# A decoder layer's input x read by partition in one queue with the weights, unread products while weights load, and another split of the last tiles

**Profile.** One profiled execution on the slowest core, in us unless ns is written; L12 is line 12 of the kernel. 1 busy time (PEld: TensorE's weight loads), 2 busy tenths in 40 slices (PEclk: granted clock), 3 DMA queues, 4 the chain that ended last, 5 costly groups with the idle time before them and its releaser, 6 DMA issues.

```text
span 845.2 us, 12938 instructions; the slowest of 8 cores (838.9 to 845.2 us)
## 1 busy us (share of the span) xinstructions
PE 776.4 (92%) x4278; PEld 395.6 (47%) x4360; DVE 445.7 (53%) x746; ACT 222.2 (26%) x391; POOL 323.0 (38%) x333
## 2 busy tenths in 40 slices
PE   0378998999999999999999999999999999999994
PEld 0344454555544545544554444444444444444672
DVE  0037445677588775557468853322113431278867
ACT  1021255345443455622531100011110001112320
POOL 4002223774565473312245500123230026546754
PEclk9679999999999999999999999999999999999998
DMA  8999996943201391258879930136362019875213
GB/s 169 175 156 207 161 235 116 203 92 76 70 26 54 122 132 68 72 92 109 105 95 153 152 51 0 57 69 100 51 100 25 1 28 153 104 90 110 92 76 124
DMA packets 108959, 85.98 MB, mean 102 GB/s; under 512 B 79712, under 2 KB 95328, under 8 KB 108896
## 3 DMA queue, kind: packets, MB, share of 16 engines
q0 software_dynamic: 94640, 39.33, 40.3%
q1 hardware_dynamic: 14256, 45.83, 16.9%
HBM read 116.08 MB, written 8.39 MB: 147 GB/s over the span
## 4 chain that ended last, share of the span: by engine, by line
PE 85%; DMA 5%; DVE 3%; issue 3%; POOL 2%; another core or an unknown queue 1%; ACT 0%; DVEq 0%; POOLq 0%; ACTq 0%
PE ps L644 35%; PE ps L671 18%; PE ps L386 9%; PE ps L395 8%; DMA arena<-w_in 5%; PE ps L464 5%; PE ps L403 3%; PE ps L471 2%; PE ps L378 1%; PE ps L504 1%; PE ps L530 1%; DVE arena L954 0%; PE ps L570 0%; PE ps L536 0%
## 5 line engine op out<-in xcount | busy, mean ns | idle before, releaser
L644 PE MATMUL ps<-arena 128*128 128x512 bf16 (+1 forms) x1492 | 307.3, 363 | 1.5
L644 PEld LDWEIGHTS ps<-arena 128*128 128x128 bf16 x1520 | 148.6, 98 | 155.6 <-issue 0.3
L671 PE MATMUL ps<-arena 128*128 128x512 bf16 x685 | 153.1, 379 | 2.5 <-DVE arena L1079 1.5
L1079 DVE TENSOR_TENSOR arena<-ps,arena 128x512 bf16<-128x512 f32 (+1 forms) x95 | 61.7, 651 | 163.8 <-PE ps L644 149.1
L830 ACT ACTIVATE arena<-ps 128x512 f32<-128x512 f32 (+1 forms) x95 | 53.3, 564 | 307.8 <-PE ps L644 307.8
L671 PEld LDWEIGHTS ps<-arena 128*128 128x128 bf16 x704 | 68.8, 98 | 83.3 <-issue 1.8
L386 PE MATMUL ps<-arena 128*128 128x512 bf16 x374 | 88.3, 383 | 6.2 <-DMA arena<-w_in 3.7
L1294 POOL TENSOR_TENSOR arena<-arena 128x1024 bf16<-128x1024 f32 x22 | 52.1, 2369 | 99.4 <-PE ps L671 99.2
L1229 POOL DMA_DIRECT2D arena<-w_gate x37 | 34.5, 933 | 141.6 <-PE ps L644 136.1
L395 PE MATMUL ps<-arena 128*128 128x512 bf16 x368 | 85.1, 379 | 0.9
L1125 DVE TENSOR_TENSOR arena<-ps,arena 128x512 f32<-128x512 f32 x64 | 43.5, 689 | 36.8 <-PE ps L671 36.7
(11 more groups left out here) (89 smaller groups left out, 804.4 us busy)
## 6 DMA issues: line engine op xcount, KB each, us to landing
arena<-x SPq DMA_DIRECT2D x32, 512.0 KB, 6.3
arena<-w_down SPq DMA_DIRECT2D x22, 512.0 KB, 4.2
arena<-w_gate POOLq DMA_DIRECT2D x37, 256.0 KB, 4.5
arena<-w_up POOLq DMA_DIRECT2D x37, 256.0 KB, 5.2
arena<-ada_w POOLq DMA_DIRECT2D x8, 1024.0 KB, 11.7
arena<-w_in POOLq DMA_DIRECT2D x7, 1024.0 KB, 67.8
out<-arena SPq DMA_DIRECT2D x14, 512.0 KB, 2.7
arena<-ada_w POOLq DMA_DIRECT2D x2, 2048.0 KB, 33.2
```

What stands on the lines that cost most here:

```text
L644: ins = e.matmul(ps[pb + gu][:, 0:ncol], lhsT=wgu[w][:, gu, kc, :], rhs=h2T[b][:, kc, cs], start=(kc == 0), stop=(kc == 7))
L671: ins = e.matmul(ps[pb + half], lhsT=aT[:, tb, fi, t * 128:(t + 1) * 128], rhs=wd_s[:, fi, half * 512:(half + 1) * 512], start=(fi == 0), ...
L1079: e.tensor_tensor(out=aT[:, b, fi, cs], in0=ps[2 * (k % 2) + 1][:, 0:ncol], in1=sgate[k % 4][:, 0:ncol], op=ALU.mult).then_inc(s["dve_a"], 1)
```

**Old kernel.**

| what | us |
|---|---|
| median of 3 executions | 840.73 (840.55 to 841.18) |
| the profiled execution | 846.71 |
| its span on the slowest core | 845.2 (cores: 838.9 to 845.2) |
| TensorE busy | 776.4 (92%) |
| VectorE / GpSimd / ScalarE busy | 445.7 / 323.0 / 222.2 |

**Task.**

```python
mod = sc @ ada_w[layer] + ada_b[layer]              # sc = silu(c), six vectors of 1024
h = x * (1.0 + scale_m) + shift_m                   # x: 2048 x 1024
mix = _hybrid_mixer(h, w_in[layer], conv_w[layer], w_out[layer])
x = _layernorm(DN_ALPHA * x + gate_m * mix, ln1_g[layer], ln1_b[layer])
h = x * (1.0 + scale_f) + shift_f
ff = _swiglu(h, w_gate[layer], w_up[layer], w_down[layer])
x = _layernorm(DN_ALPHA * x + gate_f * ff, ln2_g[layer], ln2_b[layer])
```

**Modification.** The host lays out ada_w, w_in, w_gate with w_up, and x so that what one partition receives in one transfer is contiguous; x comes by channel on the partitions, so its 128 transposes go, and ScalarE and VectorE modulate it from SBUF. The first two blocks of x stand in GpSimd's queue between the weights. The first modulation weights come in four transfers, and after the third and the fourth TensorE runs 16 and 8 products that nobody reads. The convolution's fillers in steps 4 to 8 are spread anew. The last tile but one is finished by ScalarE and GpSimd, not by VectorE.

```diff
-ADA_FIRST = [1, 0]
+ADA_FIRST = [2, 3, 0, 1]
...
-        F[n] = [[c[0]] + x(2, 4 * n - 8, 4 * n - 7), x(2, 4 * n - 7, 4 * n - 5), [c[1]] + x(2, 4 * n - 5, 4 * n - 4), ada(n - 1) + [c[2]]]
-    for n in (4, 5, 6, 7):
-        c = conv(4 + n)
-        F[n] = [[c[0]], [], [c[1]] + ada(n - 1), [c[2]]]
-    F[7][3] += x(3, 0, 2)
-    F[8] = [x(3, 2, 4), x(3, 4, 6), x(3, 6, 8) + ada(7), [("c1", 12)]]
+        F[n] = [[c[0]] + x(2, 4 * n - 8, 4 * n - 7), ada(n - 1) + x(2, 4 * n - 7, 4 * n - 5), [c[1]] + x(2, 4 * n - 5, 4 * n - 4), [c[2]]]
+    c = conv(8) + conv(9) + conv(10) + conv(11)
+    F[4] = [[c[0]], [], [c[1]] + ada(3), []]
+    F[5] = [[c[2]], [], [c[3]] + ada(4), [c[4]]]
+    F[6] = [[c[5]], [], [c[6]] + ada(5), []]
+    F[7] = [[c[7]], [], [c[8]] + ada(6), [c[9]]]
+    F[8] = [[c[10]] + x(3, 0, 2), x(3, 2, 4), [c[11]] + ada(7), [("c1", 12)]]
+    F[8][2] = [c[11]] + x(3, 4, 8) + ada(7)
...
 # TensorE
-            for dc in range(7):
-                x_group(dc, dc + 1)
             e.wait_ge(s["act_sc"], 1)
-            for i, blk in enumerate(ADA_FIRST):
+            for i in range(4):
                 e.wait_ge(d_ada[2 + i], 16)
-                for half in range(2):
-                    mod_columns(adab[i][:, :, half * 512:(half + 1) * 512], 0, VEC_COL[2 * blk + half])
+                mod_columns(adab[i], (4, 4, 5, 6)[i], (0, 4, 0, 0)[i])
+                if i >= 2:
+                    idle_products((16, 8)[i - 2])
...
+            def idle_products(count):
+                for _ in range(count):
+                    e.matmul(ps[7], lhsT=adab[0][:, 6, 0:128], rhs=adab[0][:, 7, :], start=True, stop=True)
...
-            for dc in range(8):
...
-                x_group(dc, dc)
...
 # ScalarE
-                elif p[0] == "dn" and p[1] == 2 and 1 <= p[2] < NT - 1:
+                elif p[0] == "dn" and p[1] == 2 and 1 <= p[2]:
                     x2_norm(p[2] - 1)
...
 # VectorE
-            for n in (NT - 2, NT - 1):
-                for half in range(2):
-                    finish_half(n, half)
+            for half in range(2):
+                finish_half(half)
...
 # GpSimd
-            for i, blk in enumerate(ADA_FIRST):
-                e.dma_start(out=adab[i], in_=adaw_v[:, :, blk * 1024:(blk + 1) * 1024]).then_inc(d_ada[2 + i], 16)
-            for j in range(7):
-                e.dma_start(out=win[:, j, :, :], in_=win_v[:, :, j * 512:(j + 1) * 512]).then_inc(d_win[j], 16)
+            for i in range(2):
+                ada_load(adab[i], d_ada[2 + i], ADA_FIRST[i])
+            x_load(0)
+            for i in range(2, 4):
+                ada_load(adab[i], d_ada[2 + i], ADA_FIRST[i])
+            e.dma_start(out=win[:, 0, 0:4, :], in_=win_d[:, 0, 0:4, :]).then_inc(d_win[0], 16)
+            e.dma_start(out=win[:, 0, 4:8, :], in_=win_d[:, 0, 4:8, :]).then_inc(s["d_win0b"], 16)
+            for j in range(1, 4):
+                win_load(j)
+            e.wait_ge(s["act_h"], 4)
+            e.wait_ge(s["dve_h"], 4)
+            x_load(1)
+            for j in range(4, 7):
+                win_load(j)
...
-                e.dma_start(out=wgu[w][:, 0, :, :], in_=wg_v[:, :, fc * 128:(fc + 1) * 128]).then_inc(d_wgu[w], 16)
-                e.dma_start(out=wgu[w][:, 1, :, :], in_=wu_v[:, :, fc * 128:(fc + 1) * 128]).then_inc(d_wgu[w], 16)
+                e.dma_start(out=wgu[w], in_=wgu_d[fc, :, :, :, :]).then_inc(d_wgu[w], 16)
...
                     n = p[2]
+                    if n == NT - 1:
+                        affine_x2(n - 1)
                     rstd_row(n, l2[n % 2], s["dve_mv2"], s["pl_ve2"], s["pl_rstd2"], s["act_x2"])
...
 # host
+        ada_w_l=f(np.asarray(ada_w[0]).reshape(8, 128, 12, 512).transpose(1, 2, 0, 3)),
+        w_in_l=f(np.asarray(w_in[0]).reshape(8, 128, 7, 512).transpose(1, 2, 0, 3)),
+        w_gu_l=f(np.stack([np.asarray(w_gate[0]), np.asarray(w_up[0])]).reshape(2, 8, 128, NFC, 128).transpose(3, 2, 0, 1, 4)),
+        m["x_l"] = f(np.asarray(x[b]).reshape(S // 512, 512, 8, 128).transpose(0, 3, 2, 1))
```

More of the change, by code:

```diff
@@ L96, in filler_banks @@
 def filler_banks(items):
-    B = {("x", 16 + dc): dc % 4 for dc in range(8)}
-    B.update({("x", 24 + dc): dc for dc in range(4)})
-    B["c1", 4] = 0
+    B = {("c1", 4): 0}
     B.update({("h2", g): (2, 3, 2, 3, 0, 1, 2, 3)[g] for g in range(8)})
@@ L188, in build @@
     c_d = din("c_l", [128, 8])
-    adaw_d = din("ada_w", [D, 6 * D])
-    adabT_d = din("ada_bT", [128, 48])
+    adaw_d = din("ada_w_l", [128, 12, 8, 512])
+    xT_d = din("x_l", [NB, 128, 8, 512])
+    cst_d = din("consts", [128, 216])
     adabg_d = din("ada_bg", [2, D])
-    win_d = din("w_in", [D, NIN])
-    convw_d = din("convw_l", [128, 12])
+    win_d = din("w_in_l", [128, 7, 8, 512])
     wout_d = din("w_out", [D, D])
@@ L196, in build @@
     ln1b_d = din("ln1_b", [1, D])
[L197 to L200, removed]
+    wgu_d = din("w_gu_l", [NFC, 128, 2, 8, 128])
     wd_d = din("w_down", [DFF, D])
@@ L223, in build @@
     identb = A.alloc([128], BF16)
[L224 to L227, removed]
+    cst = A.alloc([216], F32)
+    maskT = cst[:, 0:128]
+    gL4, vdec, eps4 = cst[:, 128:132], cst[:, 132:136], cst[:, 136:140]
+    convw = cst[:, 140:152].rearrange("p (a b) -> p a b", a=4)
+    abT = cst[:, 152:200]
+    lnT = cst[:, 200:216]
     halo = A.alloc([4, 2], F32)
@@ L258, in build @@
     X0 = A.off
-    xblk = A.alloc([4, D], F32)
+    xblk = A.alloc([8, 512], F32)
     H0 = A.off
@@ L295, in build @@
     wgu += [A.alloc([2, 8, 128], BF16, at=X0 + 4096 * i) for i in range(3)]
-    adab = [A.alloc([8, 1024], BF16, at=at) for at in (Y0 + 8192, Y0 - 16384)]
+    adab = [A.alloc([8, 512], BF16, at=at) for at in (Y0 + 8192, Y0 + 16384, Y0 - 16384, Y0 - 8192)]
     adal = [A.alloc([8, 512], BF16, at=at) for at in (G0, Y0 - 8192)]
@@ L310, in build @@
     names = (
[L312 removed]
[1 row of a table added]
         "d_xt0 d_xt1 d_wgu0 d_wgu1 d_wgu2 d_wgu3 d_wgu4 d_wgu5 d_wgu6 d_out0 d_out1 d_out2 d_out3 d_wd0 d_wd1 "
[L314 to L316 removed]
[1 row of a table added]
+        "pe_ada pe_qk pe_vg pe_c1 pe_c2 pe_c3 pe_trqk pe_S pe_r pe_T pe_try pe_out pe_h2 pe_gu pe_dn "
         "act_sc act_h act_v act_sg act_yT act_cs act_qkT act_u16 act_rn act_x1 act_h2 act_si act_x2 "
@@ L326, in build @@
         s = {k: st.enter_context(nc.semaphore(k)) for k in names}
-        d_ada = [s["d_ada%d" % i] for i in range(4)]
+        d_ada = [s["d_ada%d" % i] for i in range(6)]
+        d_x = [s["d_x0"], s["d_x1"]]
         d_win = [s["d_win%d" % i] for i in range(7)]
@@ L336, in build @@
         FILL = fillers()
-        ITEMS = [it for n in range(NIT) for place in FILL[n] for it in place]
+        ITEMS = [it for n in range(NIT) for place in FILL[n] for it in place if it[0] != "x"]
         BANK = filler_banks(ITEMS)
@@ L360, in wcount @@
         def wcount(li):
-            return 32 * (li // NW + 1 if li < len(LOADS) - 3 else 1)
+            return 16 * (li // NW + 1 if li < len(LOADS) - 3 else 1)
         def pair(p):
@@ L374, in mod_columns @@
                 ins.then_inc(s["pe_ada"], 1)
[L376 to L379, removed]
             def proj_conv(j, i, bk):
@@ L405, in proj_first @@
                 return ins
-            e.wait_ge(s["d_idf"], 16)
-            e.wait_ge(s["d_x"], 64)
-            for dc in range(7):
-                x_group(dc, dc + 1)
+            def idle_products(count):
+                for _ in range(count):
+                    e.matmul(ps[7], lhsT=adab[0][:, 6, 0:128], rhs=adab[0][:, 7, :], start=True, stop=True)
             e.wait_ge(s["act_sc"], 1)
-            for i, blk in enumerate(ADA_FIRST):
+            for i in range(4):
                 e.wait_ge(d_ada[2 + i], 16)
-                for half in range(2):
-                    mod_columns(adab[i][:, :, half * 512:(half + 1) * 512], 0, VEC_COL[2 * blk + half])
[L417 to L423, removed]
+                mod_columns(adab[i], (4, 4, 5, 6)[i], (0, 4, 0, 0)[i])
+                if i >= 2:
+                    idle_products((16, 8)[i - 2])
+            for half in range(2):
+                e.wait_ge((d_win[0], s["d_win0b"])[half], 16)
+                e.wait_ge(s["act_h"], 2 * half + 2)
+                e.wait_ge(s["dve_h"], 2 * half + 2)
+                for cc in range(4):
+                    for kc in range(4 * half, 4 * half + 4):
+                        ins = e.matmul(ps[cc], lhsT=win[:, 0, kc, cc * 128:(cc + 1) * 128], rhs=hT[0][:, kc, :],
+                                       start=(kc == 0), stop=(kc == 7))
+                    if half == 1:
+                        ins.then_inc(s["pe_c1"], 1)
             e.wait_ge(d_win[1], 16)
@@ L474, in fill @@
             def fill(it):
+                if it[0] == "x":
+                    return
                 bk = ring(it)
                 left(PREV[it])
[L477 to L482, removed]
+                if it == ("c1", 4):
+                    e.wait_ge(s["dve_yc"], 1)
+                if it == ("c2", 4):
```

(111 more changed lines are left out.)

29 lines of the change are left out of this document (1 added, 28 removed), and 2 rows, old and new, of the table names.

**Outcome.** New time over old: 0.9917, so faster.

The kernel takes 833.7 us (median of 833.43, 833.65 and 834.66; the 833.5 further down is that of the first two alone) beside 840.9 us before: a ratio of 0.9917, 95% interval 0.9897 to 0.9936, some 7 us less. Two executions of 935 and 961 us, in which the cores of one die ran at a lower granted clock than the others, are left out.

The account below looks back on a forecast made before the run. The prediction took the start to be bound by transfers and the rest by TensorE. Its sum was 840.7 - 10 (start) - 3.5 (64 transposes) + 0.5 (end) = 828 us, range 818 to 836 us.

Parts of the forecast that it names:

- More bytes per microsecond with pieces of 16 KB: Start's transfers: if 16 KB pieces give a tenth more, gate products start at 89 us and about 15 us survive.
- A gain of 10 us at the start, with TensorE keeping up: Start, ahead of the gate products: TensorE, without 32 transposes of 3.66 us and waits around them, keeps up; 10 us taken.
- The later modulation load would pace the steps: Later modulation load: held TensorE until 130.91 us, now comes at 124 us, so 5 to 7 us survive at old rate.
- The unread products count nothing: Start: they raise the clock early and save about 1.5 us, but c2 waits for its weights anyway; nothing counted.
- 64 transposes off the steps, 3.5 us: Remaining 64 transposes: removal frees 7.3 us of TensorE, but they filled waits and convolution products move; 3.5 us kept.
- The end, 0.5 us lost: End: another GpSimd addition delays the last tile's rstd; VectorE loses half of its 2.73 us but starts later; 0.5 us lost.

**Why the prediction was right, and where it was off.**

The time, forecast as 828 us, was 833.7 us, inside the range of 818 to 836 us, and the direction was right. On a middle core the gain is 6.0 us at the start, up to the first retention step, and 4.8 us in the retention steps 2 to 8; 2.0 us were lost at the end.

The main cause that a run of its own shows is the TensorE time of the transposes that left the retention steps: with 64 unread transposes put back into steps 2, 3 and 8, this stretch took 5.2 us more, all that it had gained. At the start, part of the cause is that weights read in long pieces per partition arrive sooner. With ada_w and w_in alone read from their old layout, and everything else of the change kept, step 1 began at 101.7 us in the median core, beside 99.0 and 99.3 us in two runs with long pieces on that chip: some 2.5 of the 6.0 us. No run separates the rest of the start's gain (the new order of the queue, the first w_in block in two halves, x without transposes).

The long pieces also keep the new order from costing more than it brings. Without them the kernel took 850.2 us where the kernel before took 843.3 us on the same chip, because later modulation weights came too late. What they would bring in the old order is not shown.

**More bytes per microsecond with pieces of 16 KB: right, a little less than a tenth.** I allowed for a tenth more. The slowest cores of the two kernels read 31.6 MB in the first 100 us beside 29.3 MB, 8% more. On one chip, in the new order, long pieces made 30.8 MB and the old layout 29.2 MB, 5%. The Trainium skill, "DMA: Bandwidth & Descriptors", section Specifications, puts the smallest transfer for full rate at 512 B. The pieces of before lie above that (2 or 4 KB read), and still fewer bytes came; the measurement decides.

**A gain of 10 us at the start, with TensorE keeping up: the step that failed.** I had 15 us for a tenth more bytes, with the gate products at 89 us, and took 10; 6.0 us came, and the gate products started at 97.5 us on the middle core. The rate was near; what failed is the sentence that TensorE, freed of 32 transposes of 3.66 us and of the waits around them, would keep up. From the second w_in block on, at 51.9 us, no product ahead of the gate products waits for a transfer on that core. The products between take some 40 us at full clock (64 and 64 in 14.0 us each, 32 in 7.1 us, 24 in 5.3 us), so about 92 us was the earliest there; this is an estimate from these rows. TensorE did not reach it either. The transposes had only hidden that VectorE, which modulates half of the second block of x, came to it behind four rotary pairs. TensorE stood for 2.9 us on a middle core, and the clock fell, so that 20 products took 6.16 us instead of 4.48 us. That is 4.6 us, as much as the transposes and the wait behind them had cost (3.66 and 0.92 us). With VectorE's half moved ahead of the third rotary pair, this wait was gone and the clock stayed at full speed, step 1 began 4.6 to 4.9 us earlier than in two runs without that move on the same chip, and the kernel took 0.9849 of the time before instead of 0.9917: about 5 us that lay in this one place. The block's data were there: ScalarE began on the same block at 70.3 us, VectorE at 74.3 us.

**The later modulation load would pace the steps: wrong row.** A row of the profile before said that its products waited for a transfer until 130.9 us. That was core 0 of the profiled execution, 5 us behind the other seven; on the middle core the same products began at 126.5 us and waited for nothing. In the new kernel they begin at 115.8 us and wait for nothing either. The term was true only for short pieces: with the old layout in the new order, 3.0 to 8.5 us of such waits came at the first of these loads, and 4 to 5 us more at a later one on four of the eight.

**The unread products count nothing: right.** The 16 and 8 products that nobody reads, run while weights load, take the first 32 convolution products from 8.5 to 10 us down to 7.07 us, and TensorE then waits 1.7 to 2.4 us for the next weights. Without them the ratio was 0.9907, with them 0.9917.

**64 transposes off the steps, 3.5 us: right in kind, too small.** They freed 5.2 us by the run that put them back, of 7.3 us of TensorE time; so 2.1 us lay in waits, where I had taken 3.8 us for waits and for the moved convolution products.

**The end, 0.5 us lost: right in kind, too small.** GpSimd adds once more there, and VectorE finishes half as much. From the last down products to the end of the span it took 19.0 to 19.1 us on every core where the middle core took 17.1 us before, and with the old end put back it took 17.1 us again. GpSimd's second addition delayed the last tile's rstd as forecast (by 2.3 us on the middle core, counted from the last down products), and VectorE's last operation ends 1.0 us later. The addition also slowed VectorE: its two operations that centre the last tile took 3.10 us beside it, 1.43 us without it. That agrees with the Trainium skill, "SBUF — State Buffer", section Who interferes with whom: a VectorE instruction with two inputs in SBUF and a GpSimd instruction that reads SBUF exclude each other. The second microsecond lies between the last addition and the end of the program, where SyncE's queue stood 1.3 us in its closing wait instead of 0.2 us; why is not known. My sum had neither the slowed VectorE nor this wait.

**From core to chip.** The sum on the middle core is 6.0 + 4.8 + 0.7 - 2.0 = 9.5 us; the metric got about 7. The last core ended 1.7 to 3.3 us behind the median core in the three executions of the new kernel, and 0.4 to 1.9 us in those of the kernel before on two other chips. It is late already when step 1 begins: in five of the six profiled executions with long pieces the core that begins step 1 last also ends last, and in the sixth it is the core 0.35 us ahead of it. Two cores of the new kernel lost 1.7 us to the clock after the wait for the second weights. Filling that wait with unread products kept the clock there, but the last core stayed 2.4 us behind, since its weights came later and its clock fell after the wait for VectorE. With VectorE's half moved ahead all cores began step 1 within 1.3 us, and the last ended 1.3 us behind the median. Why a transfer reaches one core later than another stays open.

**What to carry to other kernels.**

Where transfers pace a stage, look at the length of the contiguous piece together with the order of the queue: here the new order without the long pieces was slower than the old kernel (850.2 beside 843.3 us). When work is taken off the engine in front, ask in the rows which other engine would have been late beneath it, and where in that engine's order the needed operation stands; and read such a row on a core from the middle, not only on the slowest.

**What the hardware showed that I had not expected.**

- Pieces of 2 KB against 16 KB per partition made 5% in bytes read in the first 100 us in the same order of loads (29.2 against 30.8 MB, core 4). Between the kernels before and after it was 8% (29.4 against 31.9 MB, core 4 on another chip).
- With the short pieces, one core of a neighbouring pair (0 and 1, 2 and 3, and so on) ended 5.0 to 9.6 us behind the other in 14 of 16 pairs over four executions; in the profiled one it was the even core each time (846.4 to 849.1 against 838.4 to 841.1 us), in the others not always. In the profiled execution the late core of each pair had read 0.3 to 1.4 MB less by 160 us. With the long pieces no such pattern is seen (829.7 to 832.1 us). No run tells why.
- After TensorE stood for 1.7 to 2.4 us, the granted clock near half speed cost two of eight cores 1.7 us in the next 64 products, and six nothing, in the same execution.
